# Delta stage: transposes ahead of the square sums, the last state updates and their stores in the mixing stage, the sample's masked products on whole tiles

### Which function is being tuned?

```python
q = l2norm(q) * (GDN_DK ** -0.5)
k = l2norm(k)
beta = jax.nn.sigmoid(b_raw)
g = -jnp.exp(gdn_a_log) * jax.nn.softplus(a_raw + gdn_dt_bias)
o, s_new = gdn_chunked(q, k, v, beta, g, s0, gdn_chunk)
# in gdn_chunked: per chunk and head, with g summed along the chunk
decay = jnp.exp(jnp.where(causal, g[..., :, None] - g[..., None, :], -jnp.inf))
lower = jnp.where(strict, jnp.einsum('bhnid,bhnjd->bhnij', k_beta, k) * decay, 0.0)
m = lower + jnp.eye(chunk)       # is inverted
...
o = o * lax.rsqrt(jnp.mean(o * o, -1, keepdims=True) + RMS_EPS) * gdn_norm_w
o = o * jax.nn.silu(z)
...
mix = jnp.concatenate([o, lru_out], -1) @ w_out
h1 = layer_norm(DN_ALPHA * x + mix, ln1_g, ln1_b)
# returned beside y: s_new, the last state of each head, for prompt and sample
```

### Which lines change?

At the start of the delta stage TensorE transposes v and k of the first tile ahead of the square sums of both, and waits for the cast masks only ahead of the decay rows. ScalarE squares first, and then waits only for the difference of the decay sums, which VectorE now makes first. The sample's root moves ahead of the v and k copies, and its factors ahead of the first join. The sample's two masked products are each two operations on the whole tile in place of eight per head. The state updates of the last tile and the sample, with their stores, move into the mixing stage; the states' buffer outlives the delta stage, and the shared down weights are loaded into it once the stores have landed.

```diff
@@ class Memory
+        self.states = self.sbuf(ctx, "states", 2 * H * P)         # in mixed_rows
+        self.last_decay = self.sbuf(ctx, "last_decay", 2 * H)
-        self.states = self.sbuf(ctx, "states", 2 * H * P)         # in delta_inputs
@@ delta_rule_stage, sync
-            sp.wait_ge(s_s, 2 * TILES)
-            sp.dma_start(dram["states"][0], state[0]).then_inc(s_out, 16)
-            sp.wait_ge(s_s, 2 * TILES + 2)
-            sp.dma_start(dram["states"][1], state[1]).then_inc(s_out, 16)
-            sp.wait_ge(s_out, 32)
@@ tensor
-            pe.wait_ge(s_setup, 1)
-            sums(0)
             for t in range(TILES):
                 transposed(t, 2, 0, s_vt)
                 if t:
                     k_state(t - 1)
-                else:
+                transposed(t, 1, 2, s_kt)
+                if not t:
+                    sums(0)
                     sums(TILES)
-                transposed(t, 1, 2, s_kt)
+                    pe.wait_ge(s_setup, 1)
                 decay_rows(t)
@@ scalar
-            act.wait_ge(s_setup, 1)
+            square(0)
+            act.wait_ge(s_left, 1)
             nc.scalar.activation(egd, egd, ACT.Exp).then_inc(s_egd, 1)
-            square(0)
+            square(TILES)
             root(0)
-            square(TILES)
+            root(TILES)
             for t in range(TILES):
                 v_and_k(t)
-                if not t:
-                    root(TILES)
                 decays(t)
@@ vector
+            def decayed_few(part, out, ready, done):
+
+                dve.wait_ge(ready, 2 * turn(TILES) + 2)
+                dve.wait_ge(s_et, 2 * turn(TILES) + 2)
+                steps.link(nc.vector.tensor_tensor(out[0:DEC], few(7, part), decay[0:DEC, :, 0:DEC], ALU.mult))
+                factor = norm[factor_set(TILES)][0:DEC, H:2 * H].unsqueeze(2).to_broadcast([DEC, H, DEC])
+                nc.vector.tensor_tensor(out[0:DEC], out[0:DEC], factor, ALU.mult).then_inc(done, 2)
+
             def few_step(n):
 
-                if n == 0:
-                    factors(TILES)
                 if n == 1:
-                    decayed(TILES, 0, lower_few, s_kk, s_u)
-                    decayed(TILES, 1, attn_few, s_kq, s_at)
+                    decayed_few(0, lower_few, s_kk, s_u)
+                    decayed_few(1, attn_few, s_kq, s_at)
...
-            nc.vector.memset(state[0], 0.0)
+            nc.vector.tensor_tensor(egd, gtot, gsum, ALU.subtract).then_inc(s_left, 1)
             nc.vector.tensor_copy(ident_b[:, :], C("ident"))
             nc.vector.tensor_copy(future_b[:, :].rearrange("p (h i) -> p h i", h=4),
-                                  mem.delta_consts("future").unsqueeze(1).to_broadcast([P, 4, P]))
-            nc.vector.tensor_tensor(egd, gtot, gsum, ALU.subtract).then_inc(s_setup, 1)
+                                  mem.delta_consts("future").unsqueeze(1).to_broadcast([P, 4, P])).then_inc(s_setup, 1)
             dve.wait_ge(s_egd, 1)
             read_sums(0)
             factors(0)
             read_sums(TILES)
+            nc.vector.memset(state[0], 0.0)
+            factors(TILES)
...
-            for part in (output, o_mean_square, o_factor, scale_o, update, gate):
+            nc.vector.tensor_copy(mem.last_decay[:, :].rearrange("p (t h) -> p t h", t=2), egl[:, TILES - 1:, :])
+            for part in (output, o_mean_square, o_factor, scale_o, gate):
                 for t in (TILES - 1, TILES):
-                    if part in (output, update):
+                    if part is output:
@@ mixing_stage
-    w_dn, w_router = take(FC, D), take(DC, NE)
+    w_dn, w_router = carve(mem.states, 0, FC, D), take(DC, NE)
@@ sync
-        sp.dma_start(w_dn, dram["w_sh"][:, n_gu:].rearrange("p (k n) -> p k n", k=FC)).then_inc(s_sh, 16)
         for t in ORDER[2:]:
             load_x(t)
+        for i in range(2):
+            sp.wait_ge(s_state, i + 1)
+            sp.dma_start(dram["states"][i], state[i]).then_inc(s_stored, 16)
+        sp.wait_ge(s_stored, 32)
+        sp.dma_start(w_dn, dram["w_sh"][:, n_gu:].rearrange("p (k n) -> p k n", k=FC)).then_inc(s_dnw, 16)
@@ vector, ahead of the first normalise
+        for i, bank in enumerate((6, 4)):
+            for n in range(H):
+                last = nc.vector.scalar_tensor_tensor(state[i][:, n, :], state[i][:, n, :],
+                                                      mem.last_decay[:, H * i + n:H * i + n + 1],
+                                                      mem.bank[bank + n // 4][:, P * (n % 4):P * (n % 4) + P],
+                                                      ALU.mult, ALU.add)
+            last.then_inc(s_state, 1)
```

More of the change, by code:

```diff
@@ L671, in delta_rule_stage @@
         future_b = ctx.enter_context(nc.sbuf_tensor("future_bf16", [P, 4 * P], BF16))
-        s_state, s_setup, s_egd = sem("state_loaded"), sem("masks_ready"), sem("decay_to_end_ready")
+        s_state, s_setup, s_left, s_egd = sem("state_loaded"), sem("masks_ready"), sem("decay_left_ready"), sem("decay_to_end_ready")
         s_sq, s_ss, s_ssr, s_root = sem("squares_ready"), sem("square_sums_ready"), sem("square_sums_read"), sem("roots_ready")
@@ L688, in delta_rule_stage @@
         s_v = sem("delta_vector_steps")
-        s_out = sem("states_stored")
-        spent_here = range(s_state.num, s_out.num + 1)
+        spent_here = range(s_state.num, s_v.num + 1)
         block = ctx.enter_context(nc.Block())
@@ L1211, in decayed @@
                         n = 4 * g + h
-                        product = in_bank(first_bank + g, w, w)[:, h, :] if t < TILES else few(7, first_bank)[:, n, :]
                         last = nc.vector.scalar_tensor_tensor(
-                            out[0:w, n, 0:w], product, norm[factor_set(t)][0:w, H + n:H + n + 1], decay[0:w, n, 0:w],
+                            out[0:w, n, 0:w], in_bank(first_bank + g, w, w)[:, h, :], norm[factor_set(t)][0:w, H + n:H + n + 1], decay[0:w, n, 0:w],
                             ALU.mult, ALU.mult)
                     last.then_inc(done, 1)
+            def decayed_few(part, out, ready, done):
[4 more added lines that the diff above has]
+                nc.vector.tensor_tensor(out[0:DEC], out[0:DEC], factor, ALU.mult).then_inc(done, 2)
             def few_step(n):
-                if n == 0:
-                    factors(TILES)
                 if n == 1:
-                    decayed(TILES, 0, lower_few, s_kk, s_u)
-                    decayed(TILES, 1, attn_few, s_kq, s_at)
+                    decayed_few(0, lower_few, s_kk, s_u)
+                    decayed_few(1, attn_few, s_kq, s_at)
                 level = n // 2 - 1
@@ L1445, in mixing_stage @@
              ((mem.w_out_first, 1), (mem.wide, 5), (mem.kept_wide, 2)) for i in range(n)]
-    n_work = 22912
+    n_work = 22912 - FC * D
     keep, work = work, mem.sbuf(work, "mixing_work", n_work)
@@ L1456, in mixing_stage @@
     w_gu, h1_t, ln = take(DC, 2 * FF), take(DC, TW), take(2, D)
-    w_dn, w_router = take(FC, D), take(DC, NE)
+    w_dn, w_router = carve(mem.states, 0, FC, D), take(DC, NE)
+    state = [carve(mem.states, H * P * i, H, P) for i in range(2)]
     mixed = h1_t
@@ L1475, in mixing_stage @@
     s_w = [sem(f"w_out_loaded_{i}") for i in range(5)]
-    s_sh, s_ln = sem("shared_loaded"), sem("norm_loaded")
+    s_sh, s_ln, s_dnw = sem("shared_loaded"), sem("norm_loaded"), sem("shared_down_loaded")
+    s_state, s_stored = sem("last_states_ready"), sem("states_stored")
     s_x = [sem(f"x_loaded_{t}") for t in range(TILES + 1)]
@@ L1569, in turn_h1 @@
                 pe.wait_ge(s_htr, i)
+            else:
+                pe.wait_ge(s_state, 2)
             for k in range(DC):
@@ L1578, in score @@
             if i == 0:
-                pe.wait_ge(s_sh, 48)
+                pe.wait_ge(s_sh, 32)
             else:
@@ L1621, in shared_down @@
                 pe.wait_ge(s_htr, TILES + 1)
+                pe.wait_ge(s_dnw, 16)
             elif i in (2, 4):
```

### What did one profiled run look like?

How to read it: one execution, slowest core, us unless ns; L and a number is a source line. 1 busy time by engine, 2 the same in 40 slices (tenths; PEclk the granted TensorE clock), 3 DMA queues, 4 the chain that set the end, 5 groups by cost and what they waited for, 6 DMA issues and landing times. The chain is left out here.

```text
span 1548.6 us, 21226 instructions
## 1 busy us (share of the span) xinstructions
PE 1467.8 (95%) x8276; PEld 1178.0 (76%) x8280; DVE 990.3 (64%) x1698; ACT 595.9 (38%) x887; POOL 342.6 (22%) x219
## 2 busy tenths in 40 slices
PE   7999999988998989799998999999999999999967
PEld 5999999987987988678875766667776666677623
DVE  5648877416566666306686777777777777777638
ACT  3566333232113032001113555555555555555400
POOL 0000000003222331000452333333333333334200
PEclk9999999978899999899999999999999999999989
DMA  5222222200000000630256999999999999999766
GB/s 203 80 69 82 83 94 81 83 29 1 1 1 1 28 2 1 261 129 28 79 199 216 370 369 378 369 370 374 365 367 370 366 364 368 368 370 366 259 265 281
DMA packets 55642, 313.28 MB, mean 202 GB/s; under 512 B 15169, under 2 KB 16193, under 8 KB 36097
## 3 DMA queue, kind: packets, MB, share of 16 engines
q1 hardware_dynamic: 35792, 276.19, 47.2%
q0 software_dynamic: 19760, 35.89, 6.2%
HBM read 301.37 MB, written 42.12 MB: 222 GB/s over the span
## 5 line engine op out<-in xcount | busy, mean ns | idle before, releaser
L2046 POOL DMA_INDIRECT expert_rows<-lru,slot_ids x64 | 157.1, 2455 | 302.1 <-DVE lru L2253 290.9
L317 PE MATMUL bank<-x_hi,w_hi 128*128 128x274 f32 x768 | 223.9, 291 | 0.0
L319 PE MATMUL bank<-x_hi,w_lo 128*128 128x274 f32 x768 | 223.0, 290 | 0.0
L318 PE MATMUL bank<-x_lo,w_hi 128*128 128x274 f32 x768 | 222.0, 289 | 0.0
L2237 DVE TENSOR_TENSOR gate_up_lo<-wide,gate_up_hi 128x2048 fp32r<-128x2048 f32 x84 | 192.1, 2287 | 41.9 <-ACT gate_up_hi L2182 41.9
L2110 PE MATMUL bank<-gate_up_hi,rows_hi 128*128 128x512 f32 x512 | 206.4, 403 | 2.5 <-issue 1.5
L2112 PE MATMUL bank<-gate_up_hi,rows_lo 128*128 128x512 f32 x512 | 201.2, 393 | 0.0
L2111 PE MATMUL bank<-gate_up_lo,rows_hi 128*128 128x512 f32 x512 | 200.5, 392 | 0.0
L2182 ACT ACTIVATE gate_up_hi<-wide 128x2048 fp32r<-128x2048 f32 x84 | 161.1, 1919 | 0.0
L317 PEld LDWEIGHTS bank<-x_hi,w_hi 128*128 128x128 f32 x768 | 144.9, 189 | 0.8 <-issue 0.5
L318 PEld LDWEIGHTS bank<-x_lo,w_hi 128*128 128x128 f32 x768 | 145.0, 189 | 0.3
(11 more groups left out here) (331 smaller groups left out, 2701.0 us busy)
## 6 DMA issues: line engine op xcount, KB each, us to landing
wide<-in_w_exp SPq DMA_DIRECT2D x43, 2048.0 KB, 15.2
kept_wide<-in_w_exp SPq DMA_DIRECT2D x21, 2048.0 KB, 15.1
w_out_first<-in_w_in SPq DMA_DIRECT2D x48, 512.0 KB, 3.5
wide<-in_w_exp SPq DMA_DIRECT2D x22, 1024.0 KB, 13.5
w_out_first<-in_w_exp SPq DMA_DIRECT2D x21, 1024.0 KB, 13.6
kept_rows<-in_w_exp SPq DMA_DIRECT2D x21, 1024.0 KB, 13.4
expert_rows<-expert_rows SPq DMA_DIRECT2D x5, 1536.0 KB, 20.4
wide<-in_w_out SPq DMA_DIRECT2D x5, 1024.0 KB, 10.1
```

The source lines that it names most:

```text
L317: nc.tensor.matmul(out, wh[:, k, :], x_hi[:, k, at], start=(k == 0), stop=False)
L318: nc.tensor.matmul(out, wh[:, k, :], x_lo[:, k, at], start=False, stop=False)
L319: last = nc.tensor.matmul(out, wl[:, k, :], x_hi[:, k, at], start=False, stop=(k == DC - 1))
L2046: return pool.indirect_dma_start(out=dram["expert_rows"], out_offset=bass.IndirectOffsetOnAxis(ap=index, axis=0), in_=source, in_offset=No ...
```

### How fast was the old version?

| | us |
|---|---|
| time, median of 3 runs | 1550.1 (1547.83 to 1550.11) |
| the profiled execution | 1550.39 |
| its span | 1548.6 |
| PE busy | 1467.8 (95%) |
| DVE busy | 990.3 (64%) |
| ACT busy | 595.9 (38%) |
| POOL busy | 342.6 (22%) |
| delta stage, start to the first matmul of mixing | 330.8 to 635.05 |

### Faster or slower?

Run time went down by 1.1%.

| | before | after |
|---|---|---|
| time, median (lowest to highest), us | 1550.11 (1547.83 to 1550.35) | 1530.78 (1528.43 to 1533.76) |
| ratio after to before, 95% interval | | 0.989 [0.9877, 0.9903] |
| the profiled execution and its span, us | 1550.39, 1548.6 | 1528.92, 1527.1 |
| delta stage, start to first product of mixing, us | 304.25 | 286.35 |

The change makes the kernel faster. The two medians differ by 19.3 us; the ratio, which I go by, means 17.1 us of 1550.11, with an interval of 15.0 to 19.1. The forecast was 11. The two traces differ by 17.9 us in the delta stage, so the change acted where it was made.

What follows compares the result with a forecast made beforehand. No engine is saturated in the delta stage; a chain of matrix steps, their readers and decay rows waiting in turn bounds it. 4 + 2.3 + 3.9 + 1 = 11 us off 1550.1 gave 1539 us, range 1533 to 1545.

Steps and rivals of the forecast that it cites:

- The start: Delta stage's start: transposes first and squares at once end the sums near 338.5, first masked product near 350; 4 us gained.
- 11.4 us from the sums' end to the product: Delta stage's start: ScalarE's new order gives some back, 11.4 us from sums to first masked product where it was 10.7.
- The first joins: First joins: sample's factors leave VectorE, about 1.3 us waited for; masked products fall from 2.61 to about 1.6; together 2.3.
- The end: Delta stage's end: without updates ahead of gates and the wait for the last store, mixing begins near 631.2; 3.9 us gained.
- A kept clock at mixing's start: Start of mixing: a shorter TensorE pause may keep the clock up, worth 1 us.
- The strongest rival: Mixing: stores and late down weights collide with output weights' loads, TensorE waits some 15 us, giving 1554; chance of slower 0.03.

### Why the forecast of 11 us was too small, and what the gain is made of

The main cause of the measured gain is the new order at the stage's start. The squares no longer wait for the cast masks, and TensorE transposes v and k instead of standing idle. Added to a kernel that had only the new end, this order took the delta stage from 299.1 to 290.6 us; added to one that had the new end and the new sample work, from 297.8 to 286.4. So it gives 8.5 or 11.4 of the 17.9 us that the full change takes from the stage (304.25 to 286.35 in the traces). The new end gives 4.6, the sample's part 4.2 on top of the new start and 1.3 with the old one, and 0.5 is spread over what repeats to within 1 us.

Much of the start's gain comes by TensorE's clock. With the squares freed and the sums still ahead of the transposes the stage took 288.9 us, 8.8 less than with the old start; only 3.2 of these lie ahead of the first masked product, and the other 5.6 in later stretches of the stage, where the code is the same and the granted clock was 1.00, 0.92 and 0.97 in place of 0.66, 0.88 and 0.96. With the transposes first it took 286.4.

The times rank the parts less clearly than the traces. By the ratios to the kernel before, the new end alone gave 6.8 us; the new start on top of it 7.0 more (0.9956 to 0.9911); the new sample work on top of it 4.8 more (0.9956 to 0.9925), though the trace of that kernel, its slowest of five executions, shows only 1.3.

The measured 17.1 us are at the very edge of the forecast's range, 1533 to 1545 us, and the median of 1530.78 lies below it.

- **The start, forecast at 4 us.** The mechanism, squares at once and transposes in the idle time, was right, and its size was off: this is the first term that was mis-sized. The forecast put the end of the square sums 7.7 us after the stage's start and the first masked product at about 350. The sums ended 6.0 us after the start and the product came at 346.40: 17.05 us after the start in place of 23.27, so 6.2 us gained. The step that failed is the estimate of the sums' end. As the sums began 2.0 us after the start, an end at 7.7 would have them take 5.7 us; in fact they ran at the full level for most of their length, 3.99 us where they took 6.96. The forecast's 11.4 us from the sums' end to the product, 0.7 more than before, came out at 11.1, but in part by luck. In the kernel that had the new start and the new end, with the sample's root and factors left late, the same way took 9.0 us and the product came after only 14.95 us. So the new order around the sums made this way 1.7 us shorter, and the early sample work made it 2.1 us longer.
- **The first joins, forecast at 2.3 us.** From the first masked product to the first read of k times state the changed kernel takes 58.02 us where it took 65.05: 7.0 us. In the first join 3.3 us went. The forecast had 1.3 for the factors and 1.0 for the wide products, and no term for a subtraction of VectorE that took 2.93 us beside GpSimd's products and takes 0.69 now. The other 3.7 us lie in later joins that the diff doesn't touch: 2.1 in the second join, where the granted clock was 0.69 and is 1.00 now, and 1.6 behind it, where it was 0.88 and is 0.92. The forecast had no term for them: this is its second miss. Beside the new end, neither the start order alone nor the sample's part alone shortened the second join (9.0 and 8.5 us, where it was 8.2); both together did (6.1).
- **The end, forecast at 3.9 us.** Right: 34.46 us from the first gate behind the last join to the first product of mixing became 29.82. The same 4.6 us appear in each of the kernels with this edit.
- **A kept clock at mixing's start, forecast at 1 us.** Wrong: the first sixteen products took 6.96 us in place of 6.46, though TensorE had waited 0.7 us and not 5.3. The clock's gain was real, but it came behind the start of the stage.
- **The strongest rival, stores and late weights that collide with the loads of mixing.** It didn't happen. TensorE's products on the loaded weights follow each other without a wait, and the stores are issued at 628 us beside them; from the first normalisation to the experts the changed kernel took 124.7 us where the kernel before took 126.9 and 125.7.

How much of the start is the clock was measured by itself. Forty transposes whose results nothing reads, put into TensorE's wait at the start of the kernel with the new end and the old order of everything else, took it from 1541.23 to 1538.31 us, and the stage from 299.1 to 296.1. So about 3 us of the old start's cost was clock alone, by one trace of each. The square sums ahead of the transposes, in an otherwise full change, cost 2.6 us of the stage, for the sums then ran at the lower level, 6.99 us.

What stays open: the two traces differ by 21.5 us and the ratio says 17.1. The projection, which the change doesn't touch, was 1.45 us shorter in the second trace, and the way from mixing's first normalisation to the experts 2.2 us. A second trace of the kernel before had 125.7 us for that way where the first had 126.9, and kernels with the new end had 124.7 to 126.0, so the change is not shown to have a part in it. What sets it was not tried. The timed gain of the new end alone, 6.8 us with an interval of 4.5 to 9.0, holds the 4.6 us of its traces only near its edge. How much of the freed start is the wait for the masks, and how much the order of ScalarE and VectorE around it, was not taken apart.

### What carries over to other kernels?

Where a stage starts with TensorE waiting for a small operation elsewhere, the wait can cost more than its length, as here, where the products behind it ran at the lower level; put work that needs nothing there, and look for the gain many operations further on. An operation of VectorE that is longer than its likes is worth a look at what GpSimd does in the same microseconds, before it is counted as VectorE's own. Two parts of a change that both act on the same clock must be measured together as well as apart.

### What did the runs show of the hardware?

- The granted clock fell while TensorE was busy. In the changed kernel it was 1.00 until 334 and 0.50 from 335, while square sums with one column each still ran (331.34 to 335.33), with 0.25 us of idle time before them. Before, it stayed at 0.50 from 334 to 352, although TensorE counts as busy for 15.36 of these 18 us. A busy engine is no sign of the upper level.
- The same code took longer where more of it ran at the lower level. From the third join's masked read to the first read of k times state it took 39.44, 40.92 and 42.55 us at granted clocks of 0.96, 0.92 and 0.88, with TensorE busy throughout.
- The cast of the masks took 2.11 us beside a product of GpSimd and 0.42 us when it began before that one; the subtraction with both inputs in SBUF took 2.93, 1.78 or 0.69 us by what GpSimd did. A factor operation of the sample, also with both inputs in SBUF, took 4.30 us in the changed kernel, beside GpSimd's products of 342.71 to 346.45, and 0.15 us without them. Masked products, which read a PSUM bank, took 4.22 us both before, beside a product of GpSimd (353.80 to 357.54), and after, mostly without one. The Trainium skill's page "SBUF — State Buffer", section "SBUF: two separate sides", says of the ports that VectorE and GpSimd share that they are an exclusive lock: of a GpSimd operation and a VectorE operation in a two-port mode, or one with two SBUF inputs if the GpSimd operation reads SBUF, the one that starts first keeps the other out for its whole instruction. The subtraction agrees, with 2.93 us against 0.69, and so does the factor operation, which ended 0.02 us behind GpSimd's second product. That the cast runs in such a mode no run here shows.
